# Order of the last two weight panels over four token tiles in a two-model fp32 kernel

## Chip, cores and metric

The kernel runs on one core of a Trainium2 chip. The metric is device time in microseconds, the time of one execution as the device measures it.

## What is computed

Two transformer-like models run one after the other. The first (a four-branch block of depth 2 with RWKV, latent attention, convolution and memory attention) hands its result `x` to the second. The second is the one that matters here. It has two layers over 256 latent tokens and 256 context tokens of width 1024, and each layer is made of three sub-layers:

```python
def swiglu(h, w1, w2):
    gate, up = jnp.split(h @ w1, 2, axis=-1)
    return (jax.nn.silu(gate) * up) @ w2

def ffn_sublayer(h, m, sub, g_pre, g_post, w1, w2):
    shift, scale, gate = mods_of(m, sub)
    y = swiglu(modulate(rms_norm(h, g_pre[sub]), shift, scale), w1, w2)
    return h + MACARON_WEIGHT * gate * rms_norm(y, g_post[sub])
...
    x = ffn_sublayer(x, mod, 0, ...)
    xc = ffn_sublayer(xc, mod_c, 0, ...)
    # attention and Fourier mixing, concatenated to o, then
    o = jnp.concatenate([o_a, o_b, o_c], axis=-1) @ w_out
    x = x + gt * rms_norm(o, g_post[1])
    x = ffn_sublayer(x, mod, 2, ...)
```

In the last layer the context tokens are needed only as keys and values, so its projection and its second feed-forward run on the 256 latent tokens alone.

## The kernel before

All weights stream from memory as panels of 128 x 2048 fp32 (1 MB). SyncE loads them into a ring of two buffers (`ring`, L1672 to L1696). GpSimd splits each panel into a high half in fp32r and a low half, the remainder (`split`, L1709: L1710 writes the high half, L1712 the low one), into one of two buffers `ws`. Before a split, `come` (L1719) waits for the load and for TensorE to have left the buffer (the semaphore `used`), so the split of panel n + 2 starts when panel n has been used. Each product is then three matmuls: high x high, high x low, low x high.

There are 512 tokens in four token tiles of 128: tiles 0 and 1 are the latent tokens, 2 and 3 the context. The W2 stage (`hidden_out`, L1910) and the projection after the attention (L2059 to L2075) hold a tile of tokens as stationary operand and stream two halves of a weight row block of 1024 columns. `rows_tile` (L1864) is that for one tile and one chunk of 128 rows: six matmuls of 128 x 512 (all recorded at L1869). Tile i accumulates in the PSUM banks 2i and 2i + 1. A panel holds two chunks. A W2 stage has eleven panels, the projection four. The last two panels of each are done in `last_panels` (L1878), called once for each W2 stage and each projection: six calls in all. The argument `tiles` is 4 in the first four calls (both W2 stages and the projection of layer 0, first W2 stage of layer 1) and 2 in the last two.

In `last_panels`, `ready(j)` waits until panel j of the two has been split (and, in a W2 stage, until VectorE has made the low halves of its hidden chunks, `hs_split`), and `part(j, i)` does tile i of panel j: twelve matmuls. The last tile of a panel increments `used` (and `hs_free` after the first chunk); the other tiles of the second panel increment `acc_in`. The order of the parts is written out by hand.

What follows a stage is `transition`, in one copy for ScalarE (L2128) and one for VectorE (L2425). Both engines work strictly through their own list. ScalarE: square of output tiles 0 and 1 (`square_out`, L2085; L2092 is the square, each waits for `acc_in` or, for the last tile, for `used`), square of the new latent tile 0 (`square_in`, L2097, L2101), square of output tile 2, `square_in` of tile 1, `scaled` of tiles 0 and 1 (L2108), square of output tile 3, then the high halves of the next stage's operand (`high`, L2120, L2125), and after that the context tiles. VectorE normalises and adds each output tile to the residual (`branch`, L2389; `added`, L2398, L2401), computes inverse norms (`normed`), and makes the low halves (`low`, L2409; L2422). TensorE opens the next stage in `lead` (L1822): `transposed` (L1799, L1805) waits for `scaled`, and `stream_of` (L1810, matmuls in `parts`, L1793: L1795 to L1797) waits for the low halves and for the split of its panel. Lead works on the latent tokens first and transposes the context tokens after one panel and a half.

Of the kernel before, what the change touches and what calls it, by code (L numbers as in the profile page):

```python
# [19 lines left out]
NT = T // P  # L20
# [1559 lines left out]
def second_model(nc, io, x_tok, mod, early, out):  # L1580

    with ExitStack() as ctx:
# [207 lines left out]
        def _(pe):  # L1790
# [73 lines left out]
            def rows_tile(i, w, w_low, a, a_low, start, stop):  # L1864

                at = slice(i * P, (i + 1) * P)
                for q, (lhs, rhs) in enumerate(((a, w), (a, w_low), (a_low, w))):
                    for hf in range(2):
                        last = mm(bank[:, 2 * i + hf, :], lhs[:, at], rhs[:, hf * 512:(hf + 1) * 512],  # L1869
                                  start=start and q == 0, stop=stop and q == 2)  # L1870
                return last
# [6 lines left out]
            def last_panels(n, a, a_low, tiles, chunk=None):  # L1878

                w = [ws[:, (n + j) % 2, :, :].rearrange("p h (k c) -> p h k c", k=2) for j in range(2)]  # L1880

                def ready(j):
                    pe.wait_ge(s["split_in"], n + j + 1)
                    if n + j > SHARED:
                        pe.wait_ge(s["split_dve"], n + j + 1 - SHARED)
                    if chunk:
                        pe.wait_ge(s["hs_split"], chunk + 2 * j + 2)

                def part(j, i):
                    done = i == tiles - 1  # L1890
                    for k in range(2):
                        last = rows_tile(i, w[j][:, 0, k, :], w[j][:, 1, k, :], a[2 * j + k], a_low[2 * j + k],
                                         False, j == 1 and k == 1)
                        if done and k == 0 and chunk:
                            last.then_inc(s["hs_free"], 1)
                    if done or j == 1:
                        last.then_inc(s["used" if done else "acc_in"], 1)

                ready(0)
                for i in range(tiles - 1 if tiles > NT else tiles):  # L1900
                    part(0, i)
                ready(1)
                for i in range(NT):
                    part(1, i)
                if tiles > NT:
                    part(0, 3)
                    part(1, 2)
                    part(1, 3)

            def hidden_out(n0, e, f, tiles):  # L1910

                def one(m, g, start=False):
                    w = ws[:, (n0 + m) % 2, :, :].rearrange("p h (k c) -> p h k c", k=2)
                    pe.wait_ge(s["split_in"], g * 2 + (n0 + m + 1))
                    if n0 > SHARED:
                        pe.wait_ge(s["split_dve"], g * 2 + (n0 + m + 1 - SHARED))
                    for k in range(2):
                        pe.wait_ge(s["hs_split"], g * 4 + (f * FF + 2 * m + k + 1))
                        at = (2 * m + k) % HS
                        if start and k == 0:  # L1920
                            if e in MOD_TILES:
                                pe.wait_ge(s["wm_used"], MOD_AT[e + 1])
                            for i in (2, 3, 0, 1)[4 - tiles:]:
                                if i < 2:
                                    pe.wait_ge(s["h_free"], 2 + f * FF + FF - 1 + i)
                                last = rows_tile(i, w[:, 0, k, :], w[:, 1, k, :], hs[:, at, 0, :], hs[:, at, 1, :], True, False)
                        else:
                            last = rows_chunk(w[:, 0, k, :], w[:, 1, k, :], hs[:, at, 0, :], hs[:, at, 1, :], tiles, False)
                        last.then_inc(s["used" if k else "hs_free"], 1)
                one(0, 0, start=True)  # L1930
                with pe.Fori(0, FF // 4 - 1) as g:
                    for m in range(1, 3):
                        one(m, g)
                last_panels(n0 + FF // 2 - 2, [hs[:, (FF - 4 + k) % HS, 0, :] for k in range(4)],
                            [hs[:, (FF - 4 + k) % HS, 1, :] for k in range(4)], tiles, f * FF + FF - 4)
# [8 lines left out]
            for l in range(DEPTH):  # L1944
# [113 lines left out]
                tiles = 4 if full else 2  # L2058
                for n in range(2):  # L2059
# [13 lines left out]
                    last.then_inc(s["used"], 1)  # L2073
                pe.wait_ge(s["o_split"], item)
                last_panels(n0 + 12, [aT[:, 4 + k, :] for k in range(4)], [aT_low[:, 4 + k, :] for k in range(4)], tiles)  # L2075
                e += 1
                feed_forward(l, 2, e, f, 4 if full else 2)
# [610 lines left out]
```

## Time and profile before

| | |
|---|---|
| time, median of three runs | 2772.99 us (2771.83 to 2776.55) |
| the profiled execution | 2772.66 us, span 2770.6 us |
| granted TensorE clock, mean | 0.989 of full |
| TensorE matmuls busy | 2654.4 us (96%) |
| GpSimd busy | 1346.1 us (49%) |
| VectorE busy | 1322.8 us (48%) |
| ScalarE busy | 654.1 us (24%) |
| memory traffic | 393.24 MB, mean 142 GB/s |

The first model takes the first 1017 us or so; the second model is the rest. The calls of `last_panels` with four tiles end at about 1390, 1630, 2002 and 2376 us, the two with two tiles at about 2545 and 2761 us. In the timelines below each row has its start, its duration, engine, line, operation, and in brackets how long the engine had been idle before it and who ended that. The matmuls' ends are modelled: they start every 0.23 us and are listed as 0.39 us long, so they overlap. The granted clock is a share of the full 2.4 GHz.

### The profile page before, as it was taken

To read this page: it belongs to the slowest core of one execution; us is meant where nothing else is said; L and a number is where in the kernel's file an instruction comes from. 1 tells how busy PE (TensorE), PEld (TensorE's weight loads), DVE (VectorE), ACT (ScalarE), POOL (GpSimd) and SP (SyncE) were. 2 spreads that over 40 slices of the span, in tenths; PEclk is the share of its full clock that TensorE was granted. 3 is DMA by queue.
4 is the path that set the end of the run, shared out by engine and by line. 5 is a ranking of instruction groups with operands and counts; after the bars stand their busy time and mean duration, and the time that the engine had idled before them with its cause. 6 is when DMAs were issued, how large, how long until landed. Compare 5 with 4: busy or idle time off the path is not lost.

```text
span 2770.6 us, 42401 instructions
## 1 busy us (share of the span) xinstructions
PE 2654.4 (96%) x16880; PEld 2250.5 (81%) x16880; DVE 1322.8 (48%) x2096; ACT 654.1 (24%) x1201; POOL 1346.1 (49%) x608
## 2 busy tenths in 40 slices
PE   9999999999999979999999999999999999897998
PEld 7988788699878858888887688888788888776996
DVE  1762843267275335774332634443354553534237
ACT  3432212244231221001131730001220011425001
POOL 4830100375010015666555646666655666766886
PEclk9999999999999989999999999999999999998999
DMA  6543412454442146662222044542345533322444
GB/s 233 193 172 122 172 58 92 158 182 167 152 158 87 62 124 256 248 239 104 106 92 91 17 135 177 181 139 104 106 182 193 197 110 121 111 88 77 152 167 151
DMA packets 69700, 393.24 MB, mean 142 GB/s; under 512 B 20032, under 2 KB 21568, under 8 KB 23232
## 3 DMA queue, kind: packets, MB, share of 16 engines
q1 hardware_dynamic: 57424, 311.92, 31.8%
q10 hardware_dynamic: 12144, 79.44, 7.8%
q8 instruction: 98, 1.61, 0.2%
q14 instruction: 34, 0.28, 0.0%
HBM read 390.23 MB, written 1.10 MB: 141 GB/s over the span
## 4 chain that ended last, share of the span: by engine, by line
issue 27%; POOL 11%; POOLq 10%; PE 10%; DMA 3%; DVE 1%; SPq 1%; ACT 0%; DVEq 0%; ACTq 0%
POOL m_ws L1712 9%; POOLq L1711 8%; DMA m_ring<-in_panels 3%; PE m_bank L1869 2%; POOL m_ws L1730 1%; POOLq L1724 1%; PE m_bank L1795 1%; PE m_bank L1796 1%; PE m_bank L1797 1%; POOLq L1729 1%; PE m_bank L2002 1%; SPq L1668 1%; PE m_bank L2014 1%; PE m_bank L2029 1%; PE m_bank L1965 1%
## 5 line engine op out<-in xcount | busy, mean ns | idle before, releaser
L1795 PE MATMUL m_bank<-m_aT,m_ws 128*128 128x512 f32 (+1 forms) x1792 | 631.0, 352 | 33.4 <-DVE m_aT_low L2422 15.7
L1796 PE MATMUL m_bank<-m_aT_low,m_ws 128*128 128x512 f32 (+1 forms) x1792 | 627.6, 350 | 0.0
L1797 PE MATMUL m_bank<-m_aT,m_ws 128*128 128x512 f32 (+1 forms) x1792 | 627.3, 350 | 0.0
L1712 POOL TENSOR_TENSOR m_ws<-m_ring,m_ws 128x2048 fp32r<-128x2048 f32 x127 | 594.4, 4680 | 18.7
L1869 PE MATMUL m_bank<-m_ws,m_hs 128*128 128x512 f32 x1848 | 422.6, 390 | 4.0 <-issue 1.7
L1869 PEld LDWEIGHTS m_bank<-m_ws,m_hs 128*128 128x128 f32 x1848 | 346.0, 188 | 79.9 <-issue 7.7
L1795 PEld LDWEIGHTS m_bank<-m_aT,m_ws 128*128 128x128 f32 x1792 | 344.3, 192 | 81.3 <-issue 24.4
L1796 PEld LDWEIGHTS m_bank<-m_aT_low,m_ws 128*128 128x128 f32 x1792 | 344.5, 192 | 42.4
L1797 PEld LDWEIGHTS m_bank<-m_aT,m_ws 128*128 128x128 f32 x1792 | 344.3, 192 | 42.3
L351 POOL TENSOR_TENSOR m_ws<-m_ring,m_ws 128x2048 fp32r<-128x2048 f32 x48 | 221.5, 4629 | 316.7 <-ACT m_ws L864 316.5
L1723 POOL TENSOR_TENSOR m_small<-m_small 128x1 f32<-128x1 f32 x158 | 32.4, 205 | 542.0 <-PE m_bank L1797 365.9
L1710 POOL TENSOR_SCALAR m_ws<-m_ring 128x2048 fp32r<-128x2048 f32 x127 | 243.2, 1915 | 24.6 <-issue 19.9
L2472 DVE TENSOR_TENSOR m_hs<-m_hidT,m_hs 128x512 fp32r<-128x512 f32 (+1 forms) x88 | 138.1, 1582 | 207.0 <-ACT m_hs L2190 206.7
L415 PE MATMUL m_bank<-m_xF,m_ring 128*128 128x256 f32 x1024 | 227.9, 382 | 3.1 <-ACT m_hT L853 3.1
L2465 DVE TENSOR_TENSOR m_hidT<-m_sg,m_bank 128x512 f32<-128x512 f32 (+2 forms) x88 | 54.6, 621 | 361.6 <-ACT m_sg L2186 360.3
L2186 ACT ACTIVATE m_sg<-m_bank 128x512 f32<-128x512 f32 (+1 forms) x88 | 47.9, 544 | 752.5 <-PE m_bank L1797 752.5
L415 PEld LDWEIGHTS m_bank<-m_xF,m_ring 128*128 128x128 f32 x1024 | 194.2, 191 | 29.9 <-issue 3.3
L449 PE MATMUL m_bank<-m_xT,m_ws 128*128 128x256 f32 x752 | 213.7, 284 | 1.5 <-issue 1.5
L451 PE MATMUL m_bank<-m_xT,m_ws 128*128 128x256 f32 x752 | 211.6, 281 | 0.0
L450 PE MATMUL m_bank<-m_xT_low,m_ws 128*128 128x256 f32 x752 | 211.0, 281 | 0.0
L449 PEld LDWEIGHTS m_bank<-m_xT,m_ws 128*128 128x128 f32 x752 | 141.3, 188 | 3.2 <-issue 3.1
L451 PEld LDWEIGHTS m_bank<-m_xT,m_ws 128*128 128x128 f32 x752 | 142.7, 190 | 0.0
(356 smaller groups left out, 3633.9 us busy)
## 6 DMA issues: line engine op xcount, KB each, us to landing
m_ring<-in_panels SPq DMA_DIRECT2D x286, 1024.0 KB, 4.8
m_y<-in_w_mod_t ACTq DMA_DIRECT2D x43, 1024.0 KB, 5.0
m_prob<-in_w_mod_t ACTq DMA_DIRECT2D x21, 1024.0 KB, 4.9
m_rows<-m_gg_dram ACTq DMA_DIRECT2D x6, 1024.0 KB, 4.9
m_bias<-in_rpb SPq DMA_DIRECT2D x48, 64.0 KB, 2.7
m_rows<-in_c_rows ACTq DMA_DIRECT2D x3, 1024.0 KB, 5.3
m_ring<-in_panels SPq DMA_DIRECT2D x4, 512.0 KB, 4.9
m_hT<-in_ln_rows ACTq DMA_DIRECT2D x2, 1024.0 KB, 6.5
```

Source lines behind the costliest of these rows:

```text
L351: nc.gpsimd.tensor_tensor(ws[:, c_ % 3, 1, :], ring[:, PANEL[("in", c_)] % RING, :], ws[:, c_ % 3, 0, :].bitcast(F32), ALU.subtract).then_ ...
L415: last = mm(out[:, u * T:(u + 1) * T], w[:, u, k, :], xF[:, k, :], start=(k == 0), stop=(k == KD - 1))
L449: mm(dst, w[:, 0, u, k, :], xT[:, k, :], start=(k == 0), stop=False)
L450: mm(dst, w[:, 0, u, k, :], xT_low[:, k, :], start=False, stop=False)
L451: last = mm(dst, w[:, 1, u, k, :], xT[:, k, :], start=False, stop=(k == KD - 1))
L1710: nc.gpsimd.tensor_scalar(ws[:, p, 0, :], ring[:, p, :], 1.0, 0.0, ALU.mult, ALU.add)
L1711: pool.drain()
L1712: nc.gpsimd.tensor_tensor(ws[:, p, 1, :], ring[:, p, :], ws[:, p, 0, :].bitcast(F32), ALU.subtract)\
L1795: mm(out, w, a, start=start, stop=False)
L1796: mm(out, w, a_low, start=False, stop=False)
L1797: return mm(out, w_low, a, start=False, stop=stop)
L1869: last = mm(bank[:, 2 * i + hf, :], lhs[:, at], rhs[:, hf * 512:(hf + 1) * 512], start=start and q == 0, stop=stop and q == 2)
```

## The change

Only `last_panels` is edited, and in it only the order of the parts where there are four tiles. Before: panel 0 on tiles 0, 1, 2; wait for panel 1; panel 1 on tiles 0, 1; panel 0 on tile 3; panel 1 on tiles 2, 3. After: panel 0 on tiles 0, 1; wait for panel 1; panel 1 on tiles 0, 1; panel 0 on tiles 2, 3; panel 1 on tiles 2, 3. With two tiles both versions do the same.

```diff
                 ready(0)
-                for i in range(tiles - 1 if tiles > NT else tiles):
+                for i in range(NT):
                     part(0, i)
                 ready(1)
                 for i in range(NT):
                     part(1, i)
                 if tiles > NT:
+                    part(0, 2)
                     part(0, 3)
                     part(1, 2)
                     part(1, 3)
```

## Rows read from the trace of the kernel before

**Rows 1.** The page: the span, and busy time, share and instructions of TensorE.

```profile
span 2770.6 us, 42401 instructions
...
PE 2654.4 (96%) x16880; PEld 2250.5 (81%) x16880; DVE 1322.8 (48%) x2096; ACT 654.1 (24%) x1201; POOL 1346.1 (49%) x608
```

**Rows 2.** TensorE's timeline, first handover: start us, us, engine line, op, idle before, releaser.

```profile
1361.64 28.50 PE L1869 MATMUL m_bank<-m_ws,m_hs 128*128 128x512 f32 x125
1391.43 1.09 PE L1805 MATMUL m_bank<-m_con,m_y 128*128 128x128 f32 x8 [1.29 <-ACT m_y L2108]
1392.74 1.10 PE L1805 MATMUL m_bank<-m_con,m_y 128*128 128x128 f32 x8 [0.22 <-ACT m_y L2108]
1397.13 0.55 PE L1795 MATMUL m_bank<-m_aT,m_ws 128*128 128x256 f32 x1 [3.30 <-DVE m_aT_low L2422]
```

**Rows 3.** GpSimd's timeline at the first handover.

```profile
1368.46 0.19 POOL L1723 TENSOR_TENSOR m_small<-m_small 128x1 f32<-128x1 f32 x1 [3.61 <-PE m_bank L1869]
...
1370.88 4.85 POOL L1712 TENSOR_TENSOR m_ws<-m_ring,m_ws 128x2048 fp32r<-128x2048 f32 x1
```

**Rows 4.** ScalarE's timeline at the first handover.

```profile
1379.29 1.03 ACT L2092 ACTIVATE m_y<-m_bank 128x1024 f32<-128x1024 f32 x1 [8.73 <-PE m_bank L1869]
...
1387.45 1.03 ACT L2092 ACTIVATE m_y<-m_bank 128x1024 f32<-128x1024 f32 x1 [1.32 <-PE m_bank L1869]
...
1388.84 1.04 ACT L2101 ACTIVATE m_y<-x_tok 128x1024 f32<-128x1024 f32 x1
...
1390.24 1.13 ACT L2108 ACTIVATE m_y<-x_tok,m_small 128x1024 f32<-128x1024 f32 x1
```

**Rows 5.** VectorE's timeline at the first handover.

```profile
1369.08 2.19 DVE L2472 TENSOR_TENSOR m_hs<-m_hidT,m_hs 128x512 fp32r<-128x512 f32 x1 [3.68 <-ACT m_hs L2190]
...
1387.42 1.22 DVE L2401 TENSOR_TENSOR x_tok<-x_tok,m_bank 128x1024 f32<-128x1024 f32 x1
```

**Rows 6.** The other three handovers in time: end of the last split, first transposes.

```profile
1610.38 4.60 POOL L1712 TENSOR_TENSOR m_ws<-m_ring,m_ws 128x2048 fp32r<-128x2048 f32 x1
...
1630.93 1.09 PE L1805 MATMUL m_bank<-m_con,m_y 128*128 128x128 f32 x8 [1.29 <-ACT m_y L2108]
...
1983.14 4.85 POOL L1712 TENSOR_TENSOR m_ws<-m_ring,m_ws 128x2048 fp32r<-128x2048 f32 x1
...
2003.69 1.09 PE L1805 MATMUL m_bank<-m_con,m_y 128*128 128x128 f32 x8 [1.29 <-ACT m_y L2108]
...
2356.76 4.85 POOL L1712 TENSOR_TENSOR m_ws<-m_ring,m_ws 128x2048 fp32r<-128x2048 f32 x1
...
2377.31 1.10 PE L1805 MATMUL m_bank<-m_con,m_y 128*128 128x128 f32 x8 [1.30 <-ACT m_y L2108]
```

**Rows 7.** Timeline of the two-tile projection: split, restart of TensorE, first square.

```profile
2527.57 4.57 POOL L1712 TENSOR_TENSOR m_ws<-m_ring,m_ws 128x2048 fp32r<-128x2048 f32 x1
...
2532.28 1.17 PE L1869 MATMUL m_bank<-m_ws,m_aT 128*128 128x512 f32 x4 [1.83 <-POOL m_ws L1712]
...
2542.36 1.03 ACT L2092 ACTIVATE m_y<-m_bank 128x1024 f32<-128x1024 f32 x1 [21.17 <-PE m_bank L1869]
```

**Rows 8.** TensorE's timeline: three other idle spells.

```profile
303.51 1.97 PE L610 MATMUL m_bank<-m_work,m_con 128*128 128x256 f32 x8 [1.80 <-ACT m_work L968]
...
819.64 5.59 PE L415 MATMUL m_bank<-m_xF,m_ring 128*128 128x256 f32 x17 [1.57 <-ACT m_hT L853]
...
2400.18 0.36 PE L1795 MATMUL m_bank<-m_aT,m_ws 128*128 128x256 f32 x1 [2.09 <-ACT m_hidT L2257]
```

**Rows 9.** Stretches after idle spells: PEclk is the granted clock.

```profile
core 0: us, PE busy (x) PEld busy (x) DVE busy (x) ACT busy (x) POOL busy (x), PEclk, DMA share, GB/s
303.50:307.00 3.50, 3.38 (x19) 2.79 (x20) 2.92 (x4) 3.47 (x6) 0.00 (x0) 1.00 1.01 424
820.30:823.50 3.20, 3.20 (x10) 2.45 (x9) 2.99 (x3) 0.00 (x0) 0.00 (x0) 0.50 0.36 151
2400.60:2403.90 3.30, 3.30 (x18) 3.30 (x17) 3.30 (x2) 0.00 (x0) 3.30 (x1) 0.50 0.39 161
2533.80:2537.00 3.20, 3.20 (x9) 2.52 (x8) 0.00 (x0) 0.00 (x0) 3.05 (x2) 0.50 0.78 312
```

## The prediction

> **What bounds the kernel now.** I read the busy shares first: TensorE is busy 2654.4 of 2770.6 us [rows 1]. With so little idle time, an order change can win only where TensorE waits, and it loses wherever it adds a wait. So I looked for TensorE's idle time around the four places where a stage with four token tiles hands over to the next. The first of them, in TensorE's timeline [rows 2], reads: the stage's matmuls run without a break to 1361.64 + 28.50 = 1390.14; then 1.29 us idle until ScalarE's `scaled` row (L2108); eight transposes; 0.22 us; eight more; then 3.30 us idle until VectorE's low half (L2422). That is 4.81 us of idle time at this handover, and the others show the same pattern (1.29 or 1.30 us ahead of the transposes each time [rows 6]).
>
> The spacing of the matmuls comes from the same row: 125 matmuls in 28.50 us, the last one 0.39 us long, so (28.50 - 0.39)/124 = 0.2267 us each. One `part` (one tile, one panel) is 12 matmuls: 2.72 us. The last eight parts are 21.76 us. Counted back from 1390.14, the last two panels begin at 1368.38, and GpSimd's row that waits for the panel before them indeed starts at 1368.46 [rows 3].
>
> **What releases what.** Two chains matter. First, the split of the last panel on GpSimd (L1710, L1712) can begin only when TensorE has left the panel before the last two, since there are two split buffers. It starts at 1368.46 and ends at 1370.88 + 4.85 = 1375.73 [rows 3]: 7.3 us after TensorE has begun the first of the two panels. Before the change TensorE asks for it after three parts, at 1368.38 + 8.16 = 1376.5, so the split is hidden with 0.8 us to spare. Second, the handover. ScalarE squares tile 0 at 1379.29, and tile 2 at 1387.45 after waiting 1.32 us for TensorE; behind that, on the same queue, stand `square_in` of tile 1 (L2101, 1388.84) and `scaled` of tile 0 (L2108, 1390.24), and that last one releases the transposes at 1391.43 [rows 2, 4]. VectorE had the new tile 1 ready at 1387.42 + 1.22 = 1388.64 [rows 5], before ScalarE came to it. So what ends last ahead of the transposes is tile 2, not tiles 0 and 1: ScalarE's queue holds the tile-2 square in front of the work that the next stage needs.
>
> **The change, part by part.** It applies to four of the six calls (the W2 stages and the projection of layer 0, and the first W2 stage of layer 1); the other two have two tiles and keep their order. Nothing is added or removed: 96 matmuls per call in both orders, the same increments.
>
> (a) Part (0, 2) moves behind both parts of tiles 0 and 1. The first panel's `used` still comes after six parts, `hs_free` with it. No DMA and no split moves ahead.
>
> (b) The wait for the last panel comes after two parts instead of three. At the first handover two parts end at 1390.14 - 6 x 2.72 = 1373.82. Without a wait the next matmul would start 0.16 us before that end (0.39 - 0.2267), at 1373.66. The split ends at 1375.73. From the end of a split to the matmul it releases I take 0.14 us, from the call with two tiles, where a split ended at 2527.57 + 4.57 = 2532.14 and TensorE restarted at 2532.28 [rows 7]. So TensorE restarts at 1375.87: **2.21 us late**. The same working for the other three, from their split and their first transposes [rows 6]: projection, split end 1614.98, restart 1615.12, would have been 1629.64 - 16.32 - 0.16 = 1613.16: 1.96. Third, 1987.99, 1988.13 against 2002.40 - 16.48 = 1985.92: 2.21. Fourth, 2361.61, 2361.75 against 2376.01 - 16.48 = 2359.53: 2.22. **Sum 8.6 us.** The same `ready` waits for the low halves of the hidden chunks; the last is done at 1369.08 + 2.19 = 1371.27 [rows 5], ahead of 1373.66, so it costs nothing.
>
> (c) What it buys: tiles 0 and 1 end one part earlier less the wait, 2.72 - 2.21 = 0.5 us. Worth 0, since tile 2 ends last. Its upper bound is 0.5 us x 4 = 2 us.
>
> (d) What it costs behind the wait: everything TensorE does after it, 2.2 us late: tiles 2 and 3, the first panel's `used`, the end of the stage. ScalarE's square of tile 2 moves from 1387.45 to 1389.66, `scaled` and the transposes with it; GpSimd's split of the next stage's first panel moves too: it starts when the first panel is used, after six parts (1368.38 + 16.32 + 2.21 = 1386.91), takes the 7.3 us of [rows 3], and is done at 1394.2, ahead of the first matmul that needs it (1397.13 [rows 2], then 1399.3). The 4.81 us of idle time therefore do not shrink to absorb the wait; they move behind it. Lower bound of the cost: if the chain were not tied to tile 2, the 1.29 us of idle would absorb that much of each wait, leaving 0.92 x 3 + 0.67 = 3.4 us.
>
> (e) TensorE's clock. The new waits leave TensorE idle for 1375.87 - 1373.82 = 2.05 us (three times) and 1.80 us (the projection). The idle spells nearest in size: 1.83 us [rows 7] and 2.09 us [rows 8] were followed by stretches with a granted clock of 0.50, that is 1.2 instead of 2.4 GHz [rows 9]; 1.80 us at 303.51 was not, but 1.57 us at 819.64 was [rows 8, 9]. What a fall costs is measured at 2532.28: tile 0's last matmul should end 35 x 0.2267 + 0.39 = 8.32 us later, at 2540.60; ScalarE was released at 2542.36, some 0.06 us after the end, so 1.70 us were lost [rows 7]. Bounds: 0 and 4 x 1.7 = 6.8 us. Length alone does not sort the rows, so I take half: two falls, **3.4 us**. The stretches at half rate after the handovers exist already, and I let them stand.
>
> The Trainium skill, page "TensorE: Matmul & The Clock Gate", section "HAM oscillation", warns only of idle gaps longer than any that this change adds; by it no fall follows and the sum would be 8.6 us alone. The rows with 1.83 and 2.09 us speak against that reading. Part 1 of the same page says that the gate judges on a schedule that does not begin with the kernel, so that equal kernels can differ; the two rows of 1.80 and 1.57 us agree with that.
>
> **Sum.** 8.6 + 3.4 = 12.0 us. The profiled execution took 2772.66 us (span 2770.6), so 2784.7; the median of the three runs, 2772.99, is 0.3 higher: **2785.0 us**.
>
> **Rivals.**
> 1. The waits pass on but the clock never falls: 2773.0 + 8.6 = 2781.6 us. For: 1.80 us without a fall. Against: three of the four idle spells are longer than the one of 1.83 us that brought one. Chance 0.12.
> 2. The clock falls at all four: 2773.0 + 15.4 = 2788.4 us. For: both rows above 1.8 us fell. Chance 0.09.
> 3. The wait is there, but the idle time ahead of the transposes absorbs part of it: bound in (d), 3.4 us, 2776.4 us, within what can be told from no change. Against: ScalarE's own 1.32 us wait for tile 2 in front of `square_in` of tile 1. It would also be this case if GpSimd finished the split sooner. Chance 0.05.
> 4. Faster: handing tiles 0 and 1 over one part earlier lets ScalarE and VectorE work under four parts instead of three, and the 4.81 us of idle shrink by 2.72 each: 10.9 us, 2762 us. It decides only if the last panel's split is ready 2.2 us sooner than [rows 3] show, and if the chain hangs on tile 1. Both are read otherwise. Chance 0.04.
>
> **How the numbers follow.** The forecast (one to three falls) has 0.70. A measurement of this kernel can tell some 0.2% from no change, 5.5 us, so the line for slower is 2778.5 us. The forecast and rivals 1 and 2 lie above it: 0.91. Rival 3 lies within: 0.05. Rival 4 below: 0.04. The range takes in rivals 1 and 2 (2781.6 and 2788.4) with some 2 us on either side for the runs' own scatter (2771.83 to 2776.55 before) and for the stretches at half rate after the handovers: 2779.5 to 2790.
>
> **What would show it.** Right: in TensorE's waits, four new rows of some 2 us before L1869, released by GpSimd L1712, after the second part; ScalarE's first square (L2092) 0.5 us earlier against the start of the last two panels and its third 2.2 us later (more where the clock fell); 1.29 and 3.30 us of idle time unchanged behind the stage; in some of the four, a granted clock of 0.50 over tiles 0 and 1 of the last panel. Wrong: no such wait (step b), an idle time ahead of the transposes that has shrunk (step d), or a time under 2778 us with the waits there.

## The result, and the profile after

The changed kernel takes 2785.94 us (median of six runs, 2784.40 to 2787.64), the kernel before 2772.25 us over six runs (2770.30 to 2776.55). The ratio is 1.0043 with a 95% interval from 1.0033 to 1.0053: slower by 0.4%, 13.7 us in the medians, where 12.0 were forecast. The profiled execution took 2785.22 us, its span is 2783.2 us.

TensorE's waits in the second model from 1017 us on, which leaves out the 14.52 us ahead of its first transposes, as the view of waits groups them (total us, times, longest):

```profile
PE m_bank L1795 <- DVE m_aT_low L2423: 15.7, 5, 3.3
PE m_bank L1805 <- ACT m_y L2109: 14.9, 9, 8.9
PE m_bank L1869 <- POOL m_ws L1712: 10.4, 6, 1.9
```

The first two are what they were before: the handovers' idle time did not shrink. The third stood at 1.83 us in one wait [rows 7] and is now 10.4 in six. Four of the six are new and stand in the edited order; the sixth, 1.12 us, stands in the two-tile projection behind the old 1.83 us, where the clock did not fall this time, so that TensorE came to the last panel sooner. Here they are in TensorE's timeline, with the first transposes of the second model and of the four handovers:

```profile
1016.01 3.65 PE L1805 MATMUL m_bank<-m_con,m_y 128*128 128x128 f32 x16 [14.52 <-ACT m_y L2109]
...
1374.67 10.53 PE L1869 MATMUL m_bank<-m_ws,m_hs 128*128 128x512 f32 x38 [1.92 <-POOL m_ws L1712]
1394.19 1.09 PE L1805 MATMUL m_bank<-m_con,m_y 128*128 128x128 f32 x8 [1.29 <-ACT m_y L2109]
...
1617.75 1.20 PE L1869 MATMUL m_bank<-m_ws,m_aT 128*128 128x512 f32 x4 [1.68 <-POOL m_ws L1712]
1635.68 1.09 PE L1805 MATMUL m_bank<-m_con,m_y 128*128 128x128 f32 x8 [1.29 <-ACT m_y L2109]
...
1992.77 7.60 PE L1869 MATMUL m_bank<-m_ws,m_hs 128*128 128x512 f32 x25 [1.92 <-POOL m_ws L1712]
2012.32 1.09 PE L1805 MATMUL m_bank<-m_con,m_y 128*128 128x128 f32 x8 [1.29 <-ACT m_y L2109]
...
2370.47 4.84 PE L1869 MATMUL m_bank<-m_ws,m_hs 128*128 128x512 f32 x20 [1.92 <-POOL m_ws L1712]
2388.40 1.09 PE L1805 MATMUL m_bank<-m_con,m_y 128*128 128x128 f32 x8 [1.29 <-ACT m_y L2109]
```

Each wait is 0.16 us longer as a delay than as idle time (the next matmul would have started before the last one's end), so the four cost 3 x 2.08 + 1.84 = 8.1 us. The 1.29 us ahead of the transposes are unchanged from [rows 2, 6]. The distances between the first transposes tell where the time went without the first model, after which the first transposes stand anywhere from 1013.4 to 1020.5 us in the profiles of this case. From the second model's first transposes (1017.54 before) to the first handover it is 373.89 us before and 378.18 after, first to second handover 239.50 and 241.49, second to third 372.76 and 376.64, third to fourth 373.62 and 376.08.

GpSimd and ScalarE at the first handover, for comparison with [rows 3, 4]:

```profile
1367.39 0.19 POOL L1723 TENSOR_TENSOR m_small<-m_small 128x1 f32<-128x1 f32 x1 [3.61 <-PE m_bank L1869]
...
1369.81 4.80 POOL L1712 TENSOR_TENSOR m_ws<-m_ring,m_ws 128x2048 fp32r<-128x2048 f32 x1
```

```profile
1379.31 1.02 ACT L2093 ACTIVATE m_y<-m_bank 128x1024 f32<-128x1024 f32 x1 [9.82 <-PE m_bank L1869]
...
1390.22 1.03 ACT L2093 ACTIVATE m_y<-m_bank 128x1024 f32<-128x1024 f32 x1 [4.07 <-PE m_bank L1869]
...
1391.60 1.04 ACT L2102 ACTIVATE m_y<-x_tok 128x1024 f32<-128x1024 f32 x1
...
1393.01 1.13 ACT L2109 ACTIVATE m_y<-x_tok,m_small 128x1024 f32<-128x1024 f32 x1
```

The split ends at 1374.61 and TensorE restarts 0.06 us later. ScalarE waits 4.07 us for tile 2, where it waited 1.32 us before, and only then squares tile 1 (L2102) and scales tile 0 (L2109). The granted clock (PEclk) in the stretch behind each of the four waits:

```profile
core 0: us, PE busy (x) PEld busy (x) DVE busy (x) ACT busy (x) POOL busy (x), PEclk, DMA share, GB/s
1376.00:1379.00 3.00, 3.00 (x9) 2.32 (x8) 0.00 (x0) 0.00 (x0) 0.00 (x0) 0.50 0.73 306
1618.00:1621.00 3.00, 3.00 (x14) 2.45 (x14) 0.00 (x0) 0.18 (x1) 0.00 (x0) 1.00 0.43 98
1993.70:1996.90 3.20, 3.20 (x9) 2.50 (x8) 0.00 (x0) 0.00 (x0) 0.00 (x0) 0.52 0.92 320
2370.60:2373.60 3.00, 3.00 (x14) 2.45 (x15) 0.00 (x0) 0.06 (x1) 0.00 (x0) 1.00 0.64 186
```

Two of the four fell to 1.2 GHz, the first and the third: nine matmuls in some 3 us where fourteen fit at full rate. Those two stages are also the ones that grew by some 4 us (4.3 and 3.9) and not by some 2 (2.0 and 2.5).

### The profile page after: what moved, and what is told of

The parts are those of the page before. It is cut to its first block, busy times and chain, and to the rows that moved or that the text cites. A ratio compares the mean times of both kernels' runs of the same rounds, so it can differ in the third digit from the quotient of the medians.

```text
span 2783.2 us, 42401 instructions
## 1 busy us (share of the span) xinstructions
PE 2658.3 (96%) x16880; PEld 2252.4 (81%) x16880; DVE 1321.4 (47%) x2096; ACT 654.0 (23%) x1201; POOL 1345.8 (48%) x608
## 4 chain that ended last, share of the span: by engine, by line
issue 27%; POOL 11%; POOLq 10%; PE 9%; DMA 3%; DVE 1%; SPq 1%; ACT 0%; DVEq 0%; ACTq 0%
POOL m_ws L1712 10%; POOLq L1711 8%; DMA m_ring<-in_panels 3%; PE m_bank L1869 2%; POOLq L1724 1%; POOL m_ws L1730 1%; PE m_bank L1795 1%; PE m_bank L1796 1%; PE m_bank L1797 1%; POOLq L1729 1%; PE m_bank L2003 1%; SPq L1668 1%; PE m_bank L2015 1%; PE m_bank L2030 1%; PE m_bank L1966 1%
## 5 line engine op out<-in xcount | busy, mean ns | idle before, releaser
L1723 POOL TENSOR_TENSOR m_small<-m_small 128x1 f32<-128x1 f32 x158 | 32.4, 205 | 556.5 <-PE m_bank L1797 368.8
L449 PEld LDWEIGHTS m_bank<-m_xT,m_ws 128*128 128x128 f32 x752 | 141.2, 188 | 3.2 <-issue 3.1
L450 PEld LDWEIGHTS m_bank<-m_xT_low,m_ws 128*128 128x128 f32 x752 | 141.6, 188 | 0.2
```

Source lines behind the costliest of these rows:

```text
L449: mm(dst, w[:, 0, u, k, :], xT[:, k, :], start=(k == 0), stop=False)
L450: mm(dst, w[:, 0, u, k, :], xT_low[:, k, :], start=False, stop=False)
```

## The experiments

My theory had three parts: (1) the whole loss is the wait for the last panel, which comes before GpSimd has split it, with what the clock loses behind it; (2) the order of the parts is worth nothing by itself, since tile 2 stands in front of tile 1 in ScalarE's list; (3) the clock falls behind some of the waits. The rivals: the order itself costs, the idle time of the handover absorbs part of the wait, or tiles 0 and 1 one part earlier bring a gain that the wait hides.

### The wait alone, in the old order

With four tiles, against the kernel before (its loops written out):

```diff
                 ready(0)
                 part(0, 0)
                 part(0, 1)
+                ready(1)
                 part(0, 2)
-                ready(1)
                 part(1, 0)
                 part(1, 1)
                 part(0, 3)
                 part(1, 2)
                 part(1, 3)
```

> The order of the kernel before, with only the wait for the last panel moved: it comes after two parts (tiles 0 and 1 of the first panel) instead of three. My theory (the wait costs, the order of the parts does not): the same waits as in the changed kernel, 1.92, 1.68, 1.92 and 1.92 us of idle time released by GpSimd L1712 (8.1 us of delay), and one to three falls of TensorE's clock at 1.7 us each, so 2782 to 2787 us, like the changed kernel's 2785.9. Rival (the new order itself costs, by handing over tile 2 as it does): within 2 us of the kernel before, 2772.3.

Measured: 2786.65 us against 2773.70, ratio 1.0044 (1.0031 to 1.0058): the changed kernel's 1.0043, with no part in the new order. The view of waits:

```profile
PE m_bank L1869 <- POOL m_ws L1712: 7.4, 4, 1.9
```

The clock fell behind two of the four again, but behind others: the third (1995.80 to 1998.80) and the fourth (2371.30 to 2374.30) show 0.50, the first and the second 1.00.

```profile
1995.80:1998.80 3.00, 3.00 (x8) 2.34 (x8) 0.00 (x0) 0.00 (x0) 0.00 (x0) 0.50 0.83 328
...
2371.30:2374.30 3.00, 3.00 (x8) 2.30 (x7) 0.00 (x0) 0.00 (x0) 0.00 (x0) 0.50 0.70 224
```

So of equal waits some are followed by a fall and others are not, and the code around them does not settle it: the old wait of 1.83 us in the two-tile projection, in a call that no edit touches, is in all twelve profiles of this case, and the clock fell behind it in five (the kernel before among them [rows 9]) and not in the other seven. In the changed kernel it did not:

```profile
2545.80:2549.00 3.20, 3.20 (x16) 2.63 (x15) 0.00 (x0) 0.00 (x0) 3.05 (x2) 1.00 0.75 305
```

### The wait after one part

Against the kernel before, in the same way:

```diff
                 part(0, 0)
+                ready(1)
                 part(0, 1)
                 part(0, 2)
-                ready(1)
```

> As the run wait_alone, but the wait comes after one part. My theory: each of the four waits is one part (2.72 us) longer, 4.6 us of idle time, in all 8.1 + 10.9 = 19.0 us of delay; and an idle spell of that length brings the clock to 0.50 afterwards at all four, 6.8 us: 2798 us (2795 to 2800). If the clock's falls are not tied to the waits: 2791 us. If the idle time of the handover absorbs part of a wait (rival 3 of the prediction), it would absorb more here: under 2789 us.

Measured: 2798.51 us, ratio 1.0089 (1.0075 to 1.0104), 24.8 us over its kernel before. The idle time went from 7.4 to 18.1 us, and the cost from 13.0 to 24.8 us:

```profile
PE m_bank L1869 <- POOL m_ws L1712: 18.1, 4, 4.6
```

```profile
1372.50:1375.50 3.00, 2.99 (x7) 2.42 (x8) 0.00 (x0) 0.00 (x0) 0.00 (x0) 0.50 0.58 175
1620.20:1623.20 3.00, 3.00 (x9) 2.33 (x8) 0.00 (x0) 0.00 (x0) 0.00 (x0) 0.50 0.41 92
1999.10:2002.20 3.10, 3.10 (x8) 2.41 (x8) 0.00 (x0) 0.00 (x0) 0.00 (x0) 0.50 0.87 304
2378.00:2381.00 3.00, 3.00 (x8) 2.32 (x8) 0.00 (x0) 0.00 (x0) 0.00 (x0) 0.50 0.77 238
```

All four stretches stand at half rate, as forecast. The waits' delay (18.1 us and 4 x 0.16) and four falls at 1.70 us make 25.5 us. The idle time ahead of the transposes stayed at 1.29 or 1.30 us: the handover absorbs nothing (rival 3 would have given under 2789 us).

### The new order without the wait

```diff
+            def split_last(p):
+                nc.gpsimd.tensor_scalar(ws[:, p, 0, :], ring[:, p, :], 1.0, 0.0, ALU.mult, ALU.add)
+                pool.drain()
+                nc.gpsimd.tensor_tensor(ws[:, p, 1, 0:512], ring[:, p, 0:512], ws[:, p, 0, 0:512].bitcast(F32), ALU.subtract)\
+                    .then_inc(s["split_in"], 1)
```

It replaces the split of the last panel in the four calls. The kernel does not make the low half of the other 1536 columns there, so its last panel lacks that correction.

> The changed kernel, with the last panel's split shortened in the four calls: GpSimd makes the low half of the first 512 of its 2048 columns only, and the other columns keep the low halves of an earlier panel, so the sum of the last panel lacks its correction there. It takes some 3.5 us off the split, more than the 2.1 us that TensorE waits. My theory: the four waits are gone, and with them the whole loss: 2772 us, equal to the kernel before, with 1.29, 0.2 and 3.3 us of idle time unchanged at each handover, since tile 2's square ends last in ScalarE's queue. Rival 4 of the prediction (tiles 0 and 1 one part earlier shorten the handover): up to 10.9 us less, 2761 us. If the order itself costs: still above 2775 us.

> The control for the run new_order_short_split: the same shortened split of the last panel, with the order of the kernel before. The split was hidden already, so every theory expects 2772 us, within 1.5 us; anything else would be the price of the rewritten loops in GpSimd's list.

Measured: the new order 0.9999 (0.9990 to 1.0008), the old one 1.0003 (0.9994 to 1.0013). Take the wait away, and the new order costs nothing; and it brings nothing, although tile 0 now is handed over early. TensorE and ScalarE in the new order with the short split:

```profile
1357.69 34.16 PE L1887 MATMUL m_bank<-m_ws,m_hs 128*128 128x512 f32 x150
1393.14 1.09 PE L1823 MATMUL m_bank<-m_con,m_y 128*128 128x128 f32 x8 [1.29 <-ACT m_y L2127]
```

```profile
1378.29 1.03 ACT L2111 ACTIVATE m_y<-m_bank 128x1024 f32<-128x1024 f32 x1 [6.01 <-PE m_bank L1887]
...
1389.17 1.03 ACT L2111 ACTIVATE m_y<-m_bank 128x1024 f32<-128x1024 f32 x1 [4.05 <-PE m_bank L1887]
```

GpSimd's wait for the panel before ended at 1370.24 in this execution, at 1368.46 before [rows 3]. Counted from there tile 0 is squared after 8.05 us instead of 10.83, one part sooner; tile 2 after 18.93 instead of 18.99. ScalarE stands idle for the 4.05 us in between, and the transposes come 1.29 us after the stage as ever.

### The swap on ScalarE, in either order

```diff
                 if ins:
                     square_in(e, 0)
+                if ins:
+                    square_in(e, 1)
                 if outs > NT:
                     square_out(e - 1, 2, last_panel)
                 if ins:
-                    square_in(e, 1)
                     scaled(e, 0)
                     scaled(e, 1)
```

VectorE's `added(2)` moves up to directly behind `branch(e - 1, 2)`, ahead of the low halves.

> The changed kernel, with ScalarE's square of tile 2's output put behind its square of the new tile 1 (and VectorE's residual add of tile 2 ahead of the low halves). The waits for the last panel stay. My theory (in the changed kernel tile 2 ends last in ScalarE's queue, and tile 1 has been ready for some 2.5 us): the square of tile 1 no longer stands behind tile 2, scaled of tile 0 comes about 1.3 us sooner against the end of the stage, and the 1.29 us of idle time ahead of the transposes fall to about 0.1 in the four handovers: 4 x 1.2 = 4.8 us less than the changed kernel, 2781 us. Rival (the idle time ahead of the transposes hangs on something else, VectorE's chain): 2786 us, as the changed kernel.

> The kernel before with the same swap on ScalarE and VectorE. There tile 1's new value comes at 1388.64, after tile 2's end (1387.45), so ScalarE would square tile 1 from 1388.7 to 1390.15, then tile 2 until 1391.5, and scaled of tile 0 comes 1.3 us later than before: 4 x 1.3 = 5 us slower, 2778 to 2779 us, with 2.5 us of idle time ahead of the transposes. Rival (the swap is good in itself): 2769 to 2773 us.

Measured: the new order with the swap 1.0014 (1.0005 to 1.0023), against 1.0043 without: 8 us less by the two ratios, where 4.8 were forecast. The old order with the swap 1.0011 (1.0002 to 1.0020), 3 us slower, forecast 5. The same edit helps one order and hurts the other, which is what a race between tile 1 and tile 2 for ScalarE demands. In the new order tile 1's square waits for VectorE's residual add and then goes ahead of tile 2, and the transposes follow the stage without a gap:

```profile
1391.94 1.08 ACT L2102 ACTIVATE m_y<-x_tok 128x1024 f32<-128x1024 f32 x1 [2.54 <-DVE x_tok L2403]
...
1393.46 1.03 ACT L2093 ACTIVATE m_y<-m_bank 128x1024 f32<-128x1024 f32 x1
...
1394.85 2.19 ACT L2109 ACTIVATE m_y<-x_tok,m_small 128x1024 f32<-128x1024 f32 x2
```

```profile
1396.04 2.14 PE L1805 MATMUL m_bank<-m_con,m_y 128*128 128x128 f32 x16
1401.49 0.36 PE L1795 MATMUL m_bank<-m_aT,m_ws 128*128 128x256 f32 x1 [3.30 <-DVE m_aT_low L2424]
```

I had counted the 1.29 us and forgotten the 0.21 us between the two groups of transposes, which go too: 1.5 us per handover, 6 us in all. The other 2 us lie within the intervals. In the old order the gap ahead of the transposes grew, but all sixteen then ran together, so a part of the 1.3 us came back:

```profile
1632.21 2.14 PE L1805 MATMUL m_bank<-m_con,m_y 128*128 128x128 f32 x16 [2.11 <-ACT m_y L2108]
```

The four gaps are 2.52, 2.11, 2.13 and 2.13 us, 2.9 us more than 4 x 1.5, and the run is 3 us slower.

### The split shared by two engines

In the last panel's split of the four calls, and in VectorE's list ahead of the handover:

```diff
+                nc.gpsimd.tensor_scalar(ws[:, p, 0, :], ring[:, p, :], 1.0, 0.0, ALU.mult, ALU.add).then_inc(s["high_in"], 1)
+                pool.drain()
+                nc.gpsimd.tensor_tensor(ws[:, p, 1, 0:768], ring[:, p, 0:768], ws[:, p, 0, 0:768].bitcast(F32), ALU.subtract)
+                pool.wait_ge(s["split_dve"], k + 1)
...
+                dve.wait_ge(s["high_in"], k + 1)
+                V.tensor_tensor(ws[:, b, 1, 768:], ring[:, b, 768:], ws[:, b, 0, 768:].bitcast(F32), ALU.subtract)\
+                    .then_inc(s["split_dve"], 1)
```

> The changed kernel with the last panel's split shared in the four calls: GpSimd makes the high half and 768 columns of the low half, VectorE, idle at that time, the other 1280 columns. Computes the reference. My theory: the split is done some 2 us sooner (estimate from GpSimd's 3.35 us and VectorE's 1.23 us for 1024 columns in the last stage: GpSimd 2.6 us, VectorE 1.5 us), so 0 to 0.3 us of each wait is left, and the time is that of the kernel before, 2773 to 2776 us. If the two engines slow each other down more: half of the waits stay, 2778 us. If the order itself costs: above 2780.

> Both: the new order, the shared split and the swap on ScalarE. Computes the reference. My theory: no wait for the last panel, tile 1 ready one part earlier and squared ahead of tile 2, so the 1.29 us ahead of the transposes are gone and the 3.30 us behind them stay: 4 x 1.2 = 4.8 us less than the kernel before, 2769 us (2767 to 2771), and the version that beats both. Rival 4 of the prediction at its full size (the whole 2.72 us of each handover): 2763 us. If the swap only moves the hold-up to VectorE: 2774 us.

Measured: 1.0022 (1.0013 to 1.0031) without the swap, 0.9974 (0.9962 to 0.9985) with it. Without the swap the forecast was at most 4 us over the kernel before; it is 6. The waits are not gone but shorter, 0.70, 0.30, 0.69 and 0.70 us, 3.0 us of delay by the count used above, and I have not traced the other 3. That the order itself costs was the rival for a longer time; the short split in the new order speaks against it. With the swap the forecast was 4.8 us less than the kernel before; the ratio gives 7, the medians 4.8. The estimate of the shared split had failed. At the first handover GpSimd and VectorE show (GpSimd first):

```profile
1370.27 2.07 POOL L1763 TENSOR_TENSOR m_ws<-m_ring,m_ws 128x768 fp32r<-128x768 f32 x1 [0.17 <-issue]
...
1370.56 3.13 DVE L2450 TENSOR_TENSOR m_ws<-m_ring,m_ws 128x1280 fp32r<-128x1280 f32 x1
```

and at the projection, where VectorE was first by 0.13 us:

```profile
1610.75 3.06 POOL L1763 TENSOR_TENSOR m_ws<-m_ring,m_ws 128x768 fp32r<-128x768 f32 x1 [0.16 <-issue]
...
1610.62 1.49 DVE L2450 TENSOR_TENSOR m_ws<-m_ring,m_ws 128x1280 fp32r<-128x1280 f32 x1 [23.80 <-POOL m_ws L1761]
```

Whoever starts first takes its short time (2.07 or 1.49 us), and the other one's row is longer by about what it has to wait: VectorE's ends 1.35 us after GpSimd's, GpSimd's 1.70 us after VectorE's. The two do not work side by side but one after the other. The kernel before shows it already in its last layer, where the two share each split: VectorE's 1024 columns take 1.23 us when they start first (GpSimd's row, from 2704.39, then takes 3.33 us) and 3.45 us when GpSimd's start first (from 2716.20, 2.39 us):

```profile
2704.26 1.23 DVE L2459 TENSOR_TENSOR m_ws<-m_ring,m_ws 128x1024 fp32r<-128x1024 f32 x1 [1.81 <-POOL m_ws L1728]
...
2716.23 3.45 DVE L2459 TENSOR_TENSOR m_ws<-m_ring,m_ws 128x1024 fp32r<-128x1024 f32 x1
```

My estimate scaled VectorE's 1.23 us and GpSimd's 3.35 us to the columns, as if VectorE came first every time. At three of the four handovers GpSimd came first.

The Trainium skill, page "SBUF — State Buffer", section "Who interferes with whom", says that a VectorE instruction with two SBUF inputs contends with a GpSimd instruction that reads SBUF, that such contention is an exclusive lock, and that the order of issue decides which of the two is blocked. By that rule, the trace agrees: the order of the starts decides which row is the long one.

### The split on three engines, and the ceiling

Against the split shared by two engines (GpSimd's low half then ends, and VectorE's begins, at column 1024):

```diff
-                nc.gpsimd.tensor_scalar(ws[:, p, 0, :], ring[:, p, :], 1.0, 0.0, ALU.mult, ALU.add).then_inc(s["high_in"], 1)
+                nc.gpsimd.tensor_scalar(ws[:, p, 0, 0:1024], ring[:, p, 0:1024], 1.0, 0.0, ALU.mult, ALU.add)
...
+                    act.wait_ge(slot[n % 2], 16 * (n // 2 + 1))
+                    act.wait_ge(s["used"], n - 1)
+                    a_(ws[:, n % 2, 0, 1024:], ring[:, n % 2, 1024:], ACT.Copy).then_inc(s["high_in"], 1)
```

> The new order, the swap, and the last panel's split spread over three engines in the four calls: GpSimd makes high and low half of the first 1024 columns, ScalarE (idle then) the high half of the other 1024, VectorE their low half. Computes the reference. My theory: in the version shared by two engines 0.70, 0.31, 0.69 and 0.69 us of wait were left, 3.0 us of delay; ScalarE's copy takes 1 us and lets both low halves start and end sooner, so those waits go, and the time against the kernel before is 2 to 3 us better than there: ratio 0.9965 (0.995 to 0.998). Rival (VectorE and GpSimd slow each other whatever ScalarE does, as 3.13 us for 1280 columns against 1.23 us for 1024 suggest): the same waits, ratio 0.9974 to 0.998.

> The ceiling: the new order, the swap and the shortened split (the low half of the last panel only for its first 512 columns in the four calls, the rest keeps the low halves of an earlier panel). No wait is left. My theory: against new_order_short_split (ratio 0.9999) the swap takes away the 1.29 and 0.21 us of idle time ahead of and between the transposes, 4 x 1.5 = 6 us, and leaves 3.30 us, so 2767 to 2768 us against a kernel before of 2773.7 (ratio 0.9975 to 0.998); and since the handover is then one idle spell of 3.3 us, each handover has at most one stretch at half rate, which may bring 1 to 3 us more (ratio down to 0.9965). If the clock has no part in it, exactly 6 us.

Measured: three engines 2768.36 us against 2774.98, ratio 0.9978 (0.9968 to 0.9988); the ceiling 0.9978 (0.9970 to 0.9987). The waits are gone with three engines: at the first handover 149 recorded matmuls stand without a break, the transposes directly behind them.

```profile
1354.78 34.37 PE L1889 MATMUL m_bank<-m_ws,m_hs 128*128 128x512 f32 x149
1389.04 2.14 PE L1825 MATMUL m_bank<-m_con,m_y 128*128 128x128 f32 x16
1394.48 0.35 PE L1815 MATMUL m_bank<-m_aT,m_ws 128*128 128x256 f32 x1 [3.30 <-DVE m_aT_low L2449]
```

ScalarE's copy let both low halves start earlier: GpSimd's starts 1.6 us after its row L1726, which waits for the panel before, instead of 2.4 us, and the later of the two ends 5.3 us after that row instead of 5.9. The two engines still took turns:

```profile
1368.68 2.64 POOL L1763 TENSOR_TENSOR m_ws<-m_ring,m_ws 128x1024 fp32r<-128x1024 f32 x1
```

```profile
1368.99 3.41 DVE L2456 TENSOR_TENSOR m_ws<-m_ring,m_ws 128x1024 fp32r<-128x1024 f32 x1
```

The runs cannot tell the two-engine and the three-engine version apart; their intervals overlap. Both beat the kernel before and the changed one. My forecast of 2 to 3 us between them shows only in the traces: from the second model's first transposes to those of the last projection 1532.6 us with two engines, 1529.8 with three, 1536.4 before and 1549.7 in the changed kernel. These are single executions, with the clock's falls in them. The expectation that the swap would also keep the handover's half-rate stretches short did not hold: in the ceiling's profile three of the four last some 7 us, where the kernel before has one of that length.

## Why the prediction was right, point by point

**The wait (step b).** Shown. The four waits stand where the step put them and measure 2.08, 1.84, 2.08 and 2.08 us of delay instead of 2.21, 1.96, 2.21 and 2.22, 8.1 in place of 8.6 us. The term was over by 0.5 us because the restart came 0.06 us after the split's end and not 0.14, and the split itself took 4.80 instead of 4.85 us. Moving the wait alone gives the whole loss, and taking it away wins the whole loss back.

**What it buys (step c).** Worth 0, as the step said, and the reason holds: with the wait gone tile 0 comes 2.78 us earlier and nothing moves. Counted from GpSimd's row L1723, tile 0's square came 0.7 and 0.5 us earlier at the second and the fourth handover, near the 0.5 us of the step, and 1.1 us later at the first and the third, where the clock fell right behind the wait. Neither moved the transposes, which hang on tile 2.

**What is behind it (step d).** Shown: the idle times of 1.29 and 3.30 us moved with the stage and did not shrink, not even with a wait of 4.6 us.

**The clock (step e).** The forecast of two falls met the profile; that is in part luck, since the step took half for want of a rule, and only one of the six executions was profiled. Over the three profiled kernels that carry these waits unchanged (the changed kernel, the wait alone, the new order with the swap) the clock fell behind seven of nine waits of 1.92 us and none of three of 1.68 us; behind 4.6 us it fell four times of four (the 4.34 us of the projection among them), and behind the waits of up to 0.70 us never in eight. Behind the 1.83 us of the two-tile projection it fell five times of twelve. In the new order with the swap these are the stretches:

```profile
1378.50:1381.50 3.00, 3.00 (x9) 2.33 (x8) 0.00 (x0) 0.00 (x0) 0.00 (x0) 0.50 0.70 248
...
1993.00:1996.00 3.00, 3.00 (x9) 2.35 (x8) 0.00 (x0) 0.00 (x0) 0.00 (x0) 0.51 0.77 276
2368.60:2371.60 3.00, 3.00 (x9) 2.41 (x8) 0.00 (x0) 0.00 (x0) 0.00 (x0) 0.54 0.80 317
```

So half was a little low for 1.92 us. At 1.70 us a fall, two falls are 3.4 us. In that price the 0.06 us from tile 0's last matmul to ScalarE is in none of the rows shown; TensorE's timeline gives 0.04 us, which changes nothing.

**What the sum left out.** 8.1 + 3.4 = 11.5 us, of 13.3 us between the second model's first transposes and those of the last projection (1549.73 less 1536.40) and of 13.7 in the medians. The two-tile projection differed too: behind its 1.83 us the clock did not fall, which saves 1.7 us against the kernel before, and so TensorE met the new wait of 1.12 us, 1.3 us as a delay. The stretches at half rate after the handovers were a term that I had let stand; behind the fourth one it was longer (5.50 us at 0.51 in the row below, 3.2 us before), which costs some 1.1 us. With both the sum is 12.2 us, and 1.1 of the 13.3 stay open. These terms hang on where the clock fell in this execution, as far as these profiles can tell, and not on the edit; that 12.0 lies so near 13.7 is in part luck.

```profile
2394.20:2399.70 5.50, 5.50 (x27) 5.50 (x28) 4.96 (x11) 2.44 (x5) 1.45 (x1) 0.51 0.52 173
```

**The rivals.** No fall (2781.6 us) and all four (2788.4 us) lay on either side of the result. Rival 3, absorption, is ruled out by the waits of 4.6 us, behind which the handover's idle time is the same. Rival 4, the gain from an earlier handover, did not come. Its two conditions were the right ones, though: with the split made ready and tile 1 put in front of tile 2 on ScalarE the new order does gain, 6 to 7 us by the ratios (4.8 and 6.6 in the medians) rather than 10.9, because the 3.30 us behind the transposes stay.

## What to carry to other kernels

Before a wait is moved forward in a hand-written order, work out from the trace when its releaser ends, counted from the instruction that frees the releaser's buffer: here 7.3 us against 5.4 us of cover, and the part that was moved cost nothing itself. An earlier hand-over is worth something only if the engine that receives it is not held by something else in its own list; look for its idle time in front of the next entry. A wait of 2 us on TensorE can cost 1.7 us more in its clock.

## What was not expected of the hardware

VectorE and GpSimd subtracting from SBUF at the same time took turns: 1280 columns on VectorE took 1.49 us when it started first and 3.13 us when GpSimd did, and 768 columns on GpSimd 2.07 or 3.06 us. And the clock's answer to an idle spell differed at equal length: 1.92 us was followed by half rate seven times of nine, in other places in each profile, and 1.83 us in an unchanged call five times of twelve.
